# Post-norms of a two-layer trunk: the weighted output made ahead of its scale, and the stage entry in halves

## What was changed

The post-norm: the sum of squares of y is made for each half of 512 columns, and GpSimd adds the two sums. VectorE multiplies a half of y by the weight row as soon as that half's square is done, without the scale; when the scale is there, one operation computes x = (y times weight row) times scale + x. The entry: the conversion of the new stage's second weight unit is cut into halves on ScalarE and VectorE, with the turning of x's first half between them. On ScalarE the square of y of tile 1 now comes behind the turnings of both halves of tile 0. On TensorE both transposes of tile 0 for the next stage lie inside the last twelve matmuls of a stage, the first behind four of them, the second behind six; before, one lay behind six and the other behind all twelve.

```diff
@@ -120,7 +120,7 @@
         ident = sb("ident", [P, P])
         ones = sb("ones", [P, P])
         xss = sb("x_sumsq", [P, TT])
-        yss = sb("y_sumsq", [P, TT])
+        yss = sb("y_sumsq", [P, TT, 2])
         rstd = sb("rstd", [P, TT])
         yrs = sb("y_scale", [P, TT])
         pwv = sb("pow_base", [P, 2 * GH])
@@ -209,6 +209,7 @@
             sem("gain_cols_in"), sem("gain_cols_psum"), sem("gain_cols_done"))
         gain_in = [sem(f"gain_in{s}") for s in range(2)]
         w_hi, w_lo, w_used = sem("w_hi"), sem("w_lo"), sem("w_used")
+        half_hi = sem("entry_half_hi")
         first_in = [sem(f"first_in{k}") for k in range(2)]
         second_in = sem("second_in")
         first_hi, first_lo, second_hi, second_lo = (
@@ -634,8 +635,9 @@
                 if kind == "gdn":
                     gdn()
                 for t in range(TT):
-                    pool.wait_ge(ysq, TT * n + t + 1)
-                    link(pool.tensor_scalar(pwv[:, 12 + t:13 + t], yss[:, t:t + 1], EPS / COEF[n] ** 2, None, ALU.add))
+                    pool.wait_ge(ysq, 2 * (TT * n + t) + 2)
+                    link(pool.tensor_scalar(pwv[:, 12 + t:13 + t], yss[:, t, 0:1], yss[:, t, 1:2],
+                                            EPS / COEF[n] ** 2, ALU.add, ALU.add))
                     pool.tensor_tensor(yrs[:, t:t + 1], pwv[:, 12 + t:13 + t], mhalf[:, 0:1], ALU.pow
                                        ).then_inc(yrs_ready, 1)
 
@@ -656,6 +658,14 @@
                 if u >= SLOTS:
                     act.wait_ge(w_used, u - SLOTS + 1)
                 act.activation(whi[:, c % 3, 0:n], raw[:, c % 3, 0:n], ACT.Copy).then_inc(w_hi, 1)
+
+            def hi_half(u, c, k):
+
+                if k == 0:
+                    act.wait_ge(raw_in[c % 3], 32 * ((u - c % 3) // 3 + 1))
+                    act.wait_ge(w_used, u - SLOTS + 1)
+                at = slice(k * UNIT // 2, (k + 1) * UNIT // 2)
+                act.activation(whi[:, c % 3, at], raw[:, c % 3, at], ACT.Copy).then_inc(w_hi if k else half_hi, 1)
 
             def hi_loop(base, j, c):
 
@@ -694,8 +704,9 @@
             def square_y(n, t):
                 tile_done(act, t, y_ready, n + 1, UBASE[n + 1])
                 act.wait_ge(xsq[t], n + 1)
-                act.activation(junk[:, t, :].rearrange("p (a b) -> p a b", a=2), PS[:, 2 * t:2 * t + 2, :],
-                               ACT.Square, scale=1.0 / (32 * COEF[n]), accum_out=yss[:, t:t + 1]).then_inc(ysq, 1)
+                for h in range(2):
+                    act.activation(junk[:, t, h * 512:h * 512 + 512], PS[:, 2 * t + h, :], ACT.Square,
+                                   scale=1.0 / (32 * COEF[n]), accum_out=yss[:, t, h:h + 1]).then_inc(ysq, 1)
 
             def first_piece(k):
 
@@ -729,10 +740,11 @@
                 ti = TBASE[n]
                 if n:
                     square_y(n - 1, 0)
-                    hi(UBASE[n] + 1, 1)
+                    hi_half(UBASE[n] + 1, 1, 0)
                     turned(ti, 0)
+                    hi_half(UBASE[n] + 1, 1, 1)
+                    turned(ti, 1)
                     square_y(n - 1, 1)
-                    turned(ti, 1)
                     square_x(n)
                 else:
                     first_piece(0)
@@ -1060,7 +1072,7 @@
                                start and k == 0, stop and k == nk - 1)
                 return last
 
-            def down(c, t, sh, sl, start, stop, ks=(0, 1)):
+            def down(c, t, sh, sl, start, stop, ks=(0, 1), between=None):
 
                 for k in ks:
                     tok = slice(t * P, (t + 1) * P)
@@ -1069,6 +1081,8 @@
                         pe.matmul(PS[:, 2 * t + h, :], sh[:, k, tok], whi[:, c % 3, cols],
                                   start=start and k == 0, stop=False)
                         pe.matmul(PS[:, 2 * t + h, :], sh[:, k, tok], wlo[:, c % 3, cols], start=False, stop=False)
+                    if between:
+                        between()
                     for h in range(2):
                         cols = slice(k * D + h * 512, k * D + h * 512 + 512)
                         last = pe.matmul(PS[:, 2 * t + h, :], sl[:, k, tok], whi[:, c % 3, cols],
@@ -1080,15 +1094,15 @@
                 ti = TBASE[n]
                 if n == 0:
                     turn_x(ti, 0)
-                turn_x(ti, 1)
-                if n:
+                    turn_x(ti, 1)
+                else:
                     pe.wait_ge(w_lo, UBASE[n] + 1)
                 pe.wait_ge(xT_lo, 4 * ti + 1)
 
-            def turn_next(n):
+            def turn_next(n, m):
 
                 if n + 1 < len(stages):
-                    turn_x(TBASE[n + 1], 0)
+                    turn_x(TBASE[n + 1], m)
 
             def ffn(n):
                 f, base, ti = FFN_OF[n], UBASE[n], TBASE[n]
@@ -1171,18 +1185,18 @@
                 pe.wait_ge(hT_lo, STEPS * f + j + 1)
                 down(2, 0, lasth, lastl, False, True).then_inc(y_ready, 1)
                 down(1, 1, hTh, hTl, False, False).then_inc(w_used, 1)
-                down(2, 1, lasth, lastl, False, True, (0,))
-                turn_next(n)
+                down(2, 1, lasth, lastl, False, True, (0,), lambda: turn_next(n, 0))
+                turn_next(n, 1)
                 down(2, 1, lasth, lastl, False, True, (1,)).then_inc(w_used, 1)
 
             def out_proj(n, c0, turned=False):
 
                 base, ti = UBASE[n], TBASE[n] + 1
 
-                def part(i, t, ks=(0, 1)):
+                def part(i, t, ks=(0, 1), between=None):
                     pe.wait_ge(xT_lo, 4 * ti + 2 * (i // 2) + t + 1)
                     return down(c0 + i, t, xh[:, 2 * i:2 * i + 2, :], xl[:, 2 * i:2 * i + 2, :], i == 0, i == 3,
-                                ks)
+                                ks, between)
 
                 if not turned:
                     turn_x(ti, 0)
@@ -1202,8 +1216,8 @@
                 pe.wait_ge(w_lo, base + c0 + 4)
                 part(3, 0).then_inc(y_ready, 1)
                 part(2, 1).then_inc(w_used, 1)
-                part(3, 1, (0,))
-                turn_next(n)
+                part(3, 1, (0,), lambda: turn_next(n, 0))
+                turn_next(n, 1)
                 part(3, 1, (1,)).then_inc(w_used, 1)
 
             def swa(n):
@@ -1605,22 +1619,25 @@
                     return
                 dve.tensor_tensor(xl[at], heads(PS[:, 6 + h, :]), xh[at], ALU.subtract).then_inc(xT_lo, 1)
 
-            def scaled(n, t):
-
+            def weighted_y(n, t):
+
+                dve.wait_ge(gain_in[n % 2], 16 * (n // 2 + 1))
+                made = []
+                for h in range(2):
+                    dve.wait_ge(ysq, 2 * (TT * n + t) + h + 1)
+                    made.append(link(dve.tensor_tensor(tmp[:, h, :], PS[:, 2 * t + h, :],
+                                                       gain[:, n % 2, h * 512:h * 512 + 512], ALU.mult), wait=False))
+                return made
+
+            def update(n, t, done):
+
+                made = weighted_y(n, t)
                 dve.wait_ge(yrs_ready, TT * n + t + 1)
-                dve.wait_ge(gain_in[n % 2], 16 * (n // 2 + 1))
-                return [link(dve.scalar_tensor_tensor(out=tmp[:, h, :], in0=PS[:, 2 * t + h, :],
-                                                      scalar=yrs[:, t:t + 1],
-                                                      in1=gain[:, n % 2, h * 512:h * 512 + 512],
-                                                      op0=ALU.mult, op1=ALU.mult), wait=False) for h in range(2)]
-
-            def update(n, t, done):
-
-                made = scaled(n, t)
                 for h in range(2):
                     cols = slice(h * 512, h * 512 + 512)
                     dve.wait_ge(dve_own, made[h])
-                    dve.tensor_tensor(xs[:, t, cols], xs[:, t, cols], tmp[:, h, :], ALU.add).then_inc(done, 1)
+                    dve.scalar_tensor_tensor(out=xs[:, t, cols], in0=tmp[:, h, :], scalar=yrs[:, t:t + 1],
+                                             in1=xs[:, t, cols], op0=ALU.mult, op1=ALU.add).then_inc(done, 1)
 
             def first_piece(k):
 
@@ -1642,12 +1659,20 @@
                 dve.tensor_tensor(wlo[:, 1, at], raw[:, 1, at], whi[:, 1, at], ALU.subtract
                                   ).then_inc(w_lo if i else second_lo, 1)
 
+            def lo_entry(k):
+
+                at = slice(k * UNIT // 2, (k + 1) * UNIT // 2)
+                return dve.tensor_tensor(wlo[:, 1, at], raw[:, 1, at], whi[:, 1, at], ALU.subtract)
+
             def enter(n):
                 ti = TBASE[n]
                 if n:
                     update(n - 1, 0, x_half)
+                    dve.wait_ge(half_hi, n)
+                    lo_entry(0)
                     turned(ti, 0)
-                    lo(UBASE[n] + 1, 1)
+                    dve.wait_ge(w_hi, UBASE[n] + 2)
+                    lo_entry(1).then_inc(w_lo, 1)
                     turned(ti, 1)
                     update(n - 1, 1, x_half)
```

## The computation

```python
def rmsnorm(x, gain):
    y = x * lax.rsqrt(jnp.mean(x * x, axis=-1, keepdims=True) + NORM_EPS)
    return y * gain

def swiglu(x, w_in, w_out):                  # w_in 1024 x 5632, w_out 2816 x 1024
    gate, up = jnp.split(x @ w_in, 2, axis=-1)
    return (jax.nn.silu(gate) * up) @ w_out

for i in range(2):                           # mixer 0: windowed attention, 1: gated DeltaNet
    x = x + 0.5 * rmsnorm(swiglu(rmsnorm(x, norms[0]), ffn_w_in[0], ffn_w_out[0]), norms[1])
    x = x + rmsnorm(mixers[i](rmsnorm(x, norms[2])), norms[3])
    x = x + 0.5 * rmsnorm(swiglu(rmsnorm(x, norms[4]), ffn_w_in[1], ffn_w_out[1]), norms[5])
```

## Where the time went without the edit

| | |
|---|---|
| median of 3 runs | 1063.93 us (1063.61 to 1064.77) |
| profiled execution: its own time, its span | 1065.55 us, 1063.7 us |
| granted TensorE clock, mean | 0.992 of full speed |
| TensorE matmuls busy | 1023.0 us (96% of the span) |
| VectorE, ScalarE, GpSimd busy | 609.2, 512.6, 138.8 us (57%, 48%, 13%) |
| chain that ended last | TensorE 87%, VectorE 6%, ScalarE 3%, issue 3%, GpSimd 1% |

### Its profile

The page is one execution under the profiler, slowest core; times in us unless marked ns, Lnnn a source line. Parts: engine busy times, 40 slices in busy tenths (PEclk is TensorE's granted clock), DMA queues, the critical chain, the costliest instruction groups (busy, mean ns, idle before and its releaser), DMA issues.

```text
span 1063.7 us, 14056 instructions
## 1 busy us (share of the span) xinstructions
PE 1023.0 (96%) x5012; PEld 846.4 (80%) x5012; DVE 609.2 (57%) x738; ACT 512.6 (48%) x685; POOL 138.8 (13%) x239
## 2 busy tenths in 40 slices
PE   7999999899999999999999999999989899999997
PEld 5888888777778888887888888788869778888885
DVE  5645455667474545557455445776866566545543
ACT  6434443555463444346434444687765254444442
POOL 4600000160010000001000000126434310000000
PEclk9999999998999999999999999999989999999999
DMA  9665655361255555554656564454223036565541
GB/s 321 228 194 195 197 168 187 121 216 41 79 187 192 194 195 172 185 181 151 217 183 197 186 196 134 160 197 139 97 102 119 1 119 198 191 200 164 195 158 39
DMA packets 123814, 175.41 MB, mean 165 GB/s; under 512 B 7233, under 2 KB 98562, under 8 KB 123778
## 3 DMA queue, kind: packets, MB, share of 16 engines
q1 hardware_dynamic: 121824, 171.00, 48.7%
q0 software_dynamic: 864, 3.15, 0.8%
q10 hardware_dynamic: 1090, 0.77, 0.2%
HBM read 173.85 MB, written 1.05 MB: 164 GB/s over the span
## 4 chain that ended last, share of the span: by engine, by line
PE 87%; DVE 6%; ACT 3%; issue 3%; POOL 1%; DMA 0%; DVEq 0%; SPq 0%; ACTq 0%
PE banks L1031 18%; PE banks L1033 18%; PE banks L1032 18%; PE banks L1069 8%; PE banks L1071 8%; PE banks L1074 8%; PE banks L1333 3%; DVE xT_low L1596 2%; PE banks L1103 2%; DVE mixer_arena L1612 1%; ACT xT_high L686 1%; PE banks L1049 1%; DVE w_low L1577 1%; DVE x_rows L1623 1%; ACT squares L697 1%
## 5 line engine op out<-in xcount | busy, mean ns | idle before, releaser
L1577 DVE TENSOR_TENSOR w_low<-w_raw,w_high 128x2048 fp32r<-128x2048 f32 x156 | 358.0, 2297 | 215.4 <-ACT w_high L664 187.6
L1031 PE MATMUL banks<-w_high,xT_high 128*128 128x512 f32 (+1 forms) x880 | 350.6, 398 | 12.2 <-DVE xT_low L1596 11.7
L1033 PE MATMUL banks<-w_high,xT_low 128*128 128x512 f32 (+1 forms) x880 | 343.0, 390 | 0.0
L1032 PE MATMUL banks<-w_low,xT_high 128*128 128x512 f32 (+1 forms) x880 | 342.3, 389 | 0.0
L664 ACT ACTIVATE w_high<-w_raw 128x2048 fp32r<-128x2048 f32 x108 | 206.4, 1911 | 114.2 <-PE banks L1074 113.7
L1031 PEld LDWEIGHTS banks<-w_high,xT_high 128*128 128x128 f32 x880 | 166.2, 189 | 49.3 <-DVE xT_low L1596 9.7
L1033 PEld LDWEIGHTS banks<-w_high,xT_low 128*128 128x128 f32 x880 | 166.0, 189 | 35.3
L1032 PEld LDWEIGHTS banks<-w_low,xT_high 128*128 128x128 f32 x880 | 166.4, 189 | 31.8
L1069 PE MATMUL banks<-w_high,hT_high 128*128 128x512 f32 x320 | 124.9, 390 | 0.0
L1071 PE MATMUL banks<-w_low,hT_high 128*128 128x512 f32 x320 | 124.5, 389 | 0.0
L658 ACT ACTIVATE w_high<-w_raw 128x2048 fp32r<-128x2048 f32 x52 | 99.3, 1916 | 34.0 <-PE banks L1033 21.7
(11 more groups left out here) (238 smaller groups left out, 889.3 us busy)
## 6 DMA issues: line engine op xcount, KB each, us to landing
w_raw<-in_l_ffn_w_in SPq DMA_DIRECT2D x172, 512.0 KB, 4.7
w_raw<-in_l_ffn_w_out SPq DMA_DIRECT2D x88, 512.0 KB, 3.9
w_raw<-in_b_w_in SPq DMA_DIRECT2D x32, 512.0 KB, 4.5
w_raw<-in_a_w_in SPq DMA_DIRECT2D x10, 512.0 KB, 4.1
w_raw<-in_a_w_out SPq DMA_DIRECT2D x8, 512.0 KB, 4.3
w_raw<-in_b_w_out SPq DMA_DIRECT2D x8, 512.0 KB, 3.7
gain_rows<-in_l_norms POOLq DMA_DIRECT2D x6, 512.0 KB, 4.5
w_raw<-in_l_ffn_w_in SPq DMA_DIRECT2D x8, 256.0 KB, 4.7
```

Of the source, the lines that this page charges most:

```text
L1031: pe.matmul(dst, sh, wh, start=start, stop=False)
L1032: pe.matmul(dst, sh, wl, start=False, stop=False)
L1033: return pe.matmul(dst, sl, wh, start=False, stop=stop)
L1577: dve.tensor_tensor(wlo[:, c % 3, :], raw[:, c % 3, :], whi[:, c % 3, :], ALU.subtract).then_inc(w_lo, 1)
```

## Measured

Faster: a run takes 0.85% less time than it did.

The kernel after takes 1054.36 us (median of 7 runs, 1052.56 to 1058.29) against 1063.93 us (now of 7 runs, 1062.51 to 1064.77); the ratio is 0.9915, with a 95% interval from 0.9903 to 0.9927. The profiled execution took 1052.97 us, its span is 1051.2 us and its mean granted TensorE clock 0.995.

A forecast was written before the change was run, and what follows sets the result against it. TensorE, busy 96% of the span, was taken to bound the kernel, waiting mainly at five stage borders. Borders (6.5 us) and kernel end (1.1 us) gave 7.6 us: 1056.3 us expected, between 1053.3 and 1060.3, with 0.87 chance of faster.

The forecast's parts named there:

- the work at a border waits for x and its low halves: TensorE at stage borders: over the run 11.7 us waiting for low halves of the turned x, 1.1 us for x itself.
- The fourth wait of the border: TensorE, attention to feed-forward: a shorter wait, given no size, between those of 0.65, 0.20 and 0.64 us.
- 1.41 us leave the chain behind the scale: Post-norm: two gained operations (1.41 us) leave from behind the scale; the following two (1.28 us) stay as a fused pair.
- a split square costs 0.25 us: Post-norm square: a second accumulator read, estimated at 0.25 us, so a first half of x is ready about 1.1 us sooner.
- the first tile of the new stage starts at 291.3 instead of 292.11 us: Border into feed-forward: with the weight unit's split halved, the first tile starts at about 291.3 instead of 292.11 us.
- the transposes of tile 1 at 295.6 instead of 297.16 us: TensorE, same border: transposes of tile 1 come at about 295.6 us instead of 297.16 us.
- ScalarE's later square of tile 1 costs nothing: ScalarE at the border: the square moves back about 1.2 us behind two turnings, but VectorE was the later of the two.
- the last wait stays: TensorE, attention to feed-forward: the 0.64 us wait ending at 300.28 us remains, its end moving to about 298.8 us.
- the gain of a border: Attention to feed-forward border: the end of TensorE's last wait comes 1.4 us sooner.
- the five borders give 7 us, cut to 6.5: All five stage borders: 7 us in all, of which 6.5 are left for mixers that start less cleanly.
- the end of the kernel gives 1.1 us: Kernel end: the same 1.41 us fall out, less the 0.25 us for the second accumulator read, giving 1.1 us.
- The way to slower that was named: Entry: ScalarE's longer row becomes the chain, GpSimd's scale falls behind; each border loses 0.7 us, 1067 us; slower had chance 0.05.

## Looking back

### Why the prediction was right in direction and mechanism, and short on the size

The main cause, outright: before, VectorE's row of work behind the scale of token tile 0 sets when TensorE can go on at a stage border, and the change shortens that row, by taking work out from behind the scale and by filling the idle time that this would otherwise leave, until TensorE no longer waits for x. The chain that ended last shows it. Before, it runs at each of the five borders over the scale, x and the turned half of tile 0 and the low part of the weight unit, and at four of them on over VectorE's post-norm to x of tile 1. After, neither the scale nor x is on it: at these four borders TensorE goes from the first turned half through 18 matmuls to the transposes of tile 1 without a wait (287.10 to 291.29 us), and only the splitting of turned halves still holds it up, by 0.20 and 0.64 us. A border, from the start of the square of y of tile 0 to the end of TensorE's last wait, went from 15.49 to 13.77 us. No part alone does it. All at the border from attention to feed-forward:

| kernel | VectorE waits for the first turned half, us | last operations on x start, us after the square | border, us | gain, us | ratio of the time to before |
|---|---|---|---|---|---|
| before | 1.33 | 11.64 | 15.49 | | |
| post-norm changed alone | 2.00 | 11.23 | 15.15 | 0.34 | 0.9964 |
| entry and turnings changed alone | 0.19 | 11.31 | 15.17 | 0.32 | 0.9978 |
| the change, weight unit converted whole | 1.99 | 11.23 | 15.16 | 0.33 | 0.9976 |
| the change, turnings put back | 0.59 | 10.10 | 14.21 | 1.28 | 0.9930 |
| the change | none marked | 9.65 | 13.77 | 1.72 | 0.9915 |

In the first four kernels the chain runs over x of tile 1, and the border ends 3.85 to 3.93 us behind the start of the last operations on x. In the last two it runs over TensorE's matmuls instead, x is there before it is needed, and the distance is 4.11 and 4.12 us. By this chain, a still shorter row of the post-norm would bring nothing more at these borders; no run tried it. The first two parts gain 0.34 and 0.32 us each and 1.72 together, because each runs into what the other removes: with x sooner, VectorE waits 2.00 us for ScalarE's whole conversion; with the entry in halves, TensorE waits 0.59 us inside its last matmuls for x of tile 0, and VectorE 0.64 us for the scale of tile 1, whose square ScalarE makes later.

Point by point:

- That the work at a border waits for x and its low halves: right. TensorE's wait for the low halves fell from 11.7 to 7.2 us over the run, and its wait for x (1.1 us) went. The fourth wait of the border, called shorter, was 0.25 us: longer than one of the three named, 0.20 us.
- That 1.41 us leave the chain behind the scale and a split square costs 0.25 us: right, the second term smaller; the 0.25 was given without a row. The square with its accumulator read went from 1.11 us (284.79 to 285.90) to 1.27 us (280.58 to 281.85), 0.16 more, and VectorE's operations on x of tile 0 start 1.09 us sooner after the start of the square (3.43 us, then 2.34).
- That the first tile of the new stage starts at 291.3 instead of 292.11 us and the transposes of tile 1 at 295.6 instead of 297.16 us: right. The square of tile 0 comes 4.21 us earlier in the trace of the kernel after; with this added, they came at 291.31 and 295.50 us.
- That ScalarE's later square of tile 1 costs nothing: right, but partly by luck. It starts 7.03 us after the square of tile 0, before 6.27: 0.76 us later, where 1.2 were reckoned. VectorE, reckoned as the later of the two, came sooner as well: it took up the scale of tile 1 9.65 us after the square of tile 0, before 10.32. The scale was there at 9.38 us, before 10.09, only because GpSimd's addition ahead of it took 0.29 us instead of 1.97. With 1.97 us, the scale would have come at 11.06 us, an estimate from these rows, and VectorE would have waited some 1.4 us for it. The prediction did not reckon with that addition.
- That the last wait stays: right, 0.64 us in both. **The term that was mis-sized is the gain of a border.** The forecast put the end of that wait at 298.8 us and the gain at 1.4 us; it came, with the same 4.21 us added, at 298.56, a gain of 1.72. Of the 0.32 us, 0.10 lie in the transposes, 0.14 in the way from them to the end of the wait (3.06 us, reckoned as 3.2), and 0.08 were lost in rounding 1.48 down.
- That the five borders give 7 us, cut to 6.5 because mixers would start less cleanly: the same term, **too small, and the cut wrong.** The five gave 1.88, 1.72, 1.73, 1.73 and 1.76 us, 8.82 in all. The border into attention gained most: the wait for its second turned half fell from 1.47 to 0.41 us.
- That the end of the kernel gives 1.1 us: right, 7.24 to 6.17 us.

By the traces this makes 8.82 + 1.07 = 9.89 us, where 7.6 were forecast. The medians fell by 9.57 us, 1063.93 to 1054.36. Runs of the two kernels at the same mean granted clock of 0.995, side by side on one chip, lay 9.98 us apart (1063.84 and 1053.86). What parts a pair of single runs further is the clock: the profiled spans differ by 12.5 us (1063.7 and 1051.2), of which 2.69 fall in attention, where the granted clock of the one run fell to its lower level, behind a wait of TensorE of 1.36 us, and that of the other did not. In the other direction, three of the first seven runs of the changed kernel had a mean clock of 0.990 and took 1056.98 to 1058.29 us, the other four, at 0.995 or 0.996, 1052.56 to 1054.36. Where in those three runs the clock was low is not known, as no trace shows one.

The way to slower that was named, ScalarE's longer row as the new chain with GpSimd's scale late, did not come with the whole change. With the entry and the turnings changed alone a part of it did: VectorE stood idle 0.64 us for GpSimd's scale of tile 1, and of 1.72 us the border gained 0.32. In the whole change VectorE fills that time with the weighted rows, which need no scale, and GpSimd's addition is short.

### What to carry to other kernels

When an operation is taken out of a chain that several engines pass in turn, look at what the engine behind it does next and whose result that needs: here 1.1 us saved for x became 0.7 us of idle time on VectorE, until the conversion on ScalarE was cut and its halves laid into the gaps. Count the gain of such a change on the last operation of the row that the bound engine waits for, as long as it does wait for it (with all parts in, TensorE no longer waited for x), and count parts together, not one by one: 0.34 and 0.32 us alone were 1.72 together. Where the time of a run moves with its granted clock, compare runs at the same clock, or stretches of the traces, before putting a remainder down to the change.

### What the runs showed of the hardware

GpSimd's addition of 128 x 1 values took 1.97 us before, while VectorE made a low half of weights from two SBUF tensors, and ended with it. GpSimd and VectorE at the border before:

```profile
292.26 1.97 POOL L638 TENSOR_SCALAR pow_base<-y_sumsq 128x1 f32<-128x1 f32 x1 [5.40 <-ACT squares L697]
294.32 0.56 POOL L639 TENSOR_TENSOR y_scale<-pow_base,minus_half 128x1 f32<-128x1 f32 x1
```
```profile
291.88 2.28 DVE L1577 TENSOR_TENSOR w_low<-w_raw,w_high 128x2048 fp32r<-128x2048 f32 x1
```

After, it ran beside VectorE's weighted rows, which read one tensor from PSUM and one from SBUF, and took 0.29 us:

```profile
289.02 0.29 POOL L639 TENSOR_SCALAR pow_base<-y_sumsq 128x1 f32<-128x1 f32 x1 [6.13 <-ACT squares L708]
289.40 0.56 POOL L641 TENSOR_TENSOR y_scale<-pow_base,minus_half 128x1 f32<-128x1 f32 x1
```

The addition is not quite the same there, as it also adds the two sums. The one of the kernel before took 0.22 us for tile 0, with VectorE idle, and 0.22 us for tile 1 with the entry and the turnings changed alone, beside an operation of VectorE that read one tensor from PSUM and one from SBUF.

The Trainium skill, SBUF — State Buffer, section "SBUF: two separate sides", says that a VectorE operation with two SBUF inputs holds a port pair that GpSimd needs to read SBUF, for the whole instruction, and that the other one blocks. By that rule the trace agrees: 292.26 + 1.97 = 294.23 us lies just behind 291.88 + 2.28 = 294.16 us, and the operation with one SBUF input did not hold it up. With the weight unit whole, where the addition met the last part of the conversion, it took 1.23 us; with the post-norm changed alone, beside nearly the whole of it, 1.98 us.

Not expected either was how much of a run's time hangs on single falls of the granted clock in the attention stage: behind the one fall that a trace shows, the same stretch of work took 9.91 us at a granted clock down to 0.50 (the lower level, 1.2 GHz), and 7.25 us at full clock.
